# Gathering an expert's tokens from fp32 rows, with two more half row blocks of expert 0 outside the weight ring

### Which function is being tuned?

```python
def layer(h):                                   # h: 16 meta tokens and 256 tokens, 1024 wide, float32
    proj = rms_norm(h, attn_norm_w) @ w_in
    u_conv, q_lat, kv_lat, g_lin = split(proj)
    y_conv = conformer_conv(u_conv, ...)        # gated, 31 taps, layer norm, silu, @ w_pw2
    y_mla = mla(q_lat, kv_lat, ...)             # 8 heads, causal
    g = sigmoid(g_lin + gate_b).reshape(B, L, 2, D)
    h = h + (g[:, :, 0] * y_conv + g[:, :, 1] * y_mla) @ w_out
    return h + moe(rms_norm(h, ffn_norm_w), ...)

def moe(h, ...):                                # top 4 of 32 experts for each token
    gates, top_idx = softmax(top_val), top_k(h @ router_w + router_b, 4)
    for each expert e, with its rows xb and gates wb:
        g, u = split(xb @ w_gate_up[e] + b_gate_up[e])     # 1024 -> 2 * 1024
        g, u = minimum(g, 7), clip(u, -7, 7)
        act = (u + 1) * (g * sigmoid(1.702 * g))
        y[rows] += (act @ w_down[e] + b_down[e]) * wb      # 1024 -> 1024
```

### What was edited?

The rows for the gather are kept as one fp32 copy instead of three bf16 parts, and the place matrix is fp32 too, so that a gather has 8 x 2 matmuls. The steps on VectorE and ScalarE that made the parts go away. The mixed branches are laid out by token tile, and when a tile's projection is done its place takes a half row block of expert 0 (row blocks 1 and 6, besides 7 as before); row block 1's place is written over by the second tile's fp32 rows once expert 0's first piece is used, and row block 6's place is kept. The quarters of ring slots 0 and 3 that these would have held are loaded with quarters of later pieces from the start. The first two pieces loaded over expert 0's come in quarters as they come free. The scatter of the expert before the last is moved into the last down product.

```diff
 ORDER.update({down_piece(n, h): (n, GC + h) for n in range(E) for h in range(DC)})
 
 
-EARLY = {RING10: [1, 2, None], **{RING10 + i: [2 + i, None] for i in range(1, 2 * GC)}}
-EARLY_WORDS = {k: [0, 1024, 2048, 4096] if k == RING10 else [0, 2048, 4096] for k in EARLY}
+EARLY = {RING10: [1, 2, 3], RING10 + 1: [4, 5, 6, None], **{RING10 + i: [5 + i, None] for i in range(2, 2 * GC)}}
+EARLY_WORDS = {k: [(1024 * i, 1024 * i + 1024) for i in range(len(EARLY[k]))] if k < RING10 + 2 else [(0, 2048), (2048, 4096)]
+               for k in EARLY}
 AHEAD = RING10 + 3
-EARLY_WORDS[AHEAD] = [0, 2048, 3072]
+EARLY_WORDS[AHEAD] = [(0, 1024), (2048, 3072)]
 
 
 FINE = {gate_up_piece(E - 1, 2): [0, 2048, 4096], gate_up_piece(E - 1, 3): [0, 2048, 3072, 4096],
...
         idle, ones_early, diag = words(WB, SEQ), words(WB + SEQ, P), grid(WB + SEQ + P, 3, P)
 
         hT = grid(WB, KD, P)
-        mixT = grid(WB + 1024, KD, SEQ)
+        mixT = words(WB + 1024, KD * SEQ).rearrange("p (t k n) -> p t k n", t=2, k=KD)
         h1 = grid(WB + 3072, 2, D)
         at = WB + 5248
         at += D
...
         ph_first = grid(at, 2, SLOTS); at += 2 * SLOTS
         tk = words(at, 512); at += 512
 
-        def half_words(at):
-
-            return words(at, 64).bitcast(BF16).rearrange("p (t s) -> p t s", t=2)
-
         wp = [grid(at, 2, P), grid(WB + 5248, 2, P), grid(at + 256, 2, P)]; at += 512
-        ph = [half_words(at), half_words(WB + 5120), half_words(at + 64)]; at += 128
+        ph = [grid(at, 2, SLOTS)] + [rwt.rearrange("p k e -> p (k e)")[:, 2 * SLOTS * i:2 * SLOTS * (i + 1)].rearrange(
+            "p (t s) -> p t s", t=2) for i in range(2)]; at += 128
         pick = [words(at + 32 * i, 32).bitcast(BF16) for i in range(ROUND - 1)] + [words(WB + 5184, 32).bitcast(BF16)]; at += 128
         xe = [grid(at, KD, SLOTS), grid(WB + 5504, KD, SLOTS), grid(at + 512, KD, SLOTS)]; at += 1024
         sT = [grid(at, 2, P), grid(WB + 6016, 2, P), grid(at + 256, 2, P)]; at += 512
...
         PARTS = 3 * E
         staged = words(slot_at[3], 3 * D)
 
-        xn3 = words(WB, 3072).bitcast(BF16).rearrange("p (t s d) -> p t s d", t=2, s=3)
-        remains = xe[0].rearrange("p k s -> p (k s)").rearrange("p (b n) -> p b n", b=2)
+        xn = words(WB, 2 * D).rearrange("p (t j q) -> p t j q", t=2, j=KD)
         at = WB + 3072
-        first_up = words(WB + 5248, FF)
+        up_at = {1: words(WB + 1024, FF), 6: words(WB + 2048, FF), 7: words(WB + 5248, FF)}
         g_s = words(at, 512); at += 512
         aT = grid(at, 4, P); at += 512
         a_s = words(at, 512); at += 512
...
                         sp.wait_ge(S.part_used, value)
                     else:
                         sp.wait_ge(S.used, k - RING10 + 1)
-                    load(*piece_number(k), k % RING10, EARLY_WORDS[k][i:i + 2], in_early[k] if value else None)
+                    load(*piece_number(k), k % RING10, EARLY_WORDS[k][i], in_early[k] if i + 1 < len(EARLY[k]) else None)
 
             def load_pair(e, piece, slot):
 
...
                 load(*piece_number(k), k % RING10)
 
             sp.wait_ge(*piece_used["g", 3])
-            load_piece(0)
+            load(0, 0, 0, (0, 2 * FF))
+            load(0, 0, 0, (2 * FF, 3 * FF))
+            load(*piece_number(RING10), 0, (3 * FF, 4 * FF), in_early[RING10])
             sp.wait_ge(*piece_used["g", 5])
             load_piece(1)
             sp.wait_ge(*piece_used["g", 7])
...
             sp.wait_ge(S.mix_ready, 4)
             for k in (5, 6, 7):
                 load_piece(k)
-            sp.dma_start(first_up, weights_gu[0, (3 * GR + 1) * P:(3 * GR + 2) * P, FF:2 * FF]).then_inc(in_first_up, 16)
+            sp.dma_start(up_at[7], weights_gu[0, 7 * P:8 * P, FF:2 * FF]).then_inc(in_up[7], 16)
             sp.wait_ge(S.bias_step, BIAS_STEPS)
-            load(0, 3, 3, (0, 2 * FF))
-            load(0, 3, 3, (2 * FF, 3 * FF))
-            load(*piece_number(AHEAD), AHEAD % RING10, (3 * FF, 4 * FF), in_early[AHEAD])
-            for k in (8, 9):
-                sp.wait_ge(S.h1_ready, 3 if k == 8 else 5)
-                load_piece(k)
+            for j in range(GR):
+                load(0, 3, 3, (2 * j * FF, (2 * j + 1) * FF))
+                load(*piece_number(AHEAD), AHEAD % RING10, ((2 * j + 1) * FF, (2 * j + 2) * FF), in_early[AHEAD])
+            sp.wait_ge(S.h1_ready, 3)
+            load_piece(8)
+
+            def projected(part):
+                bank, turn, _ = plan[("ho",) + OUT_PARTS[part]]
+                sp.wait_ge(bank_full[bank], turn + 1)
+
+            projected(1)
+            sp.dma_start(up_at[1], weights_gu[0, P:2 * P, FF:2 * FF]).then_inc(in_up[1], 16)
+            projected(4)
+            sp.dma_start(up_at[6], weights_gu[0, 6 * P:7 * P, FF:2 * FF]).then_inc(in_up[6], 16)
+            load_piece(9)
 
             def next_pieces(ks, used=0, expert=0):
 
...
                 pe.wait_ge(S.sT_ready, n)
                 for k in range(KD):
                     for t in range(2):
-                        for part in range(3):
-                            last = mm(X[:, k * SLOTS:(k + 1) * SLOTS], xn3[:, t, part, k * P:(k + 1) * P],
-                                      ph[i][:, t, :], start=(t == 0 and part == 0), stop=(t == 1 and part == 2))
+                        last = mm(X[:, k * SLOTS:(k + 1) * SLOTS], xn[:, t, k, :], ph[i][:, t, :], start=(t == 0),
+                                  stop=(t == 1))
                 last.then_inc(S.gathered, 1)
 
             def turn(n, i):
...
                     k = GR * c + j
                     for o, b in ((0, G), (FF, U)):
                         w = slot_gu[slot][:, j, o:o + FF]
-                        if first and k == KD - 1 and o:
-                            pe.wait_ge(in_first_up, 16)
-                            w = first_up
+                        if first and k in up_at and o:
+                            pe.wait_ge(in_up[k], 16)
+                            w = up_at[k]
                         for half in range(2):
                             last = mm(b[64 * half:64 * half + 64, :], xe[i][:, k, :], channels(w, half),
                                       start=(k == 0 and first), stop=(k == KD - 1 and last_stops))
...
                     pe.wait_ge(S.built, 1)
                     turn(0, first)
                 last = gate_up_part(first, c, gu_of(0)[c], first=True, last_stops=False,
-                                    parts=[(0, 0), (0, FF)] if c == 0 else [(0, FF)])
+                                    parts=[(0, 0), (0, FF), (1, 0)] if c < 2 else [(0, FF)])
                 if c == GC - 1:
                     pe.wait_ge(S.bias_step, BIAS_STEPS)
                     last = biases(0, ROUND - 1, False)
                 last.then_inc(S.used, 1)
-            pe.wait_ge(S.split_ready, 2 * GC)
+            pe.wait_ge(S.rows_ready, 2 * GC)
             gather(1, SIDE[0])
             biases(1, 0, True)
             pe.wait_ge(S.seeded, 4)
...
                 last = down_fine(1, down_piece(E - 2, 1), j)
             last.then_inc(S.used, 1)
             pe.wait_ge(S.aT_ready, E)
-            scatter(E - 2, SIDE[-1])
             for h in range(DC):
                 for j in range(DR):
+                    if h == 0 and j == DR // 2:
+                        scatter(E - 2, SIDE[-1])
                     first = last_down(h, j, 0)
                     last = last_down(h, j, 1)
                 if h == DC - 1:
...
                 y = tk[:, E * t:E * (t + 1)]
                 f(y, y, ACT.Exp, bias=tk[:, 124 + t:125 + t]).then_inc(S.exp_done, 1)
 
-            def high_part(m):
+            def rows_part(m):
                 t, c = m // GC, m % GC
-                f(xn3[:, t, 0, 256 * c:256 * (c + 1)].rearrange("p (j q) -> p j q", j=GR), h1_rows(t, c), ACT.Copy,
-                  scale=rsh[:, t:t + 1]
-                  ).then_inc(S.hi_ready, 1)
-
-            def middle_part(m):
-                t, c = m // GC, m % GC
-                act.wait_ge(S.remains_ready, m + 1)
-                nc.scalar.copy(xn3[:, t, 1, 256 * c:256 * (c + 1)], remains[:, m % 2, :]).then_inc(S.mid_ready, 1)
+                f(xn[:, t, GR * c:GR * (c + 1), :], h1_rows(t, c), ACT.Copy, scale=rsh[:, t:t + 1]
+                  ).then_inc(S.rows_ready, 1)
 
             act.wait_ge(S.logits_ready, 2)
-            high_part(0)
-            high_part(1)
+            rows_part(0)
+            rows_part(1)
             for t in range(2):
                 for c in range(2):
                     n = 384 if t and c else 512
                     if t and c:
                         act.wait_ge(S.gathered_mid, 1)
                     nc.scalar.copy(psum[:, 2 * t + c, 0:n], h1[:, t, 512 * c:512 * c + n]).then_inc(S.seeded, 1)
-            for m in range(2 * GC):
-                middle_part(m)
-                if m + 2 < 2 * GC:
-                    high_part(m + 2)
+            for m in range(2, 2 * GC):
+                if m == GC:
```

(43 more changed lines are left out.)

### Where does the old version spend its time?

How to read it: one execution, slowest core, us unless ns; L and a number is a source line. 1 busy time by engine, 2 the same in 40 slices (tenths; PEclk the granted TensorE clock), 3 DMA queues, 4 the chain that set the end, 5 groups by cost and what they waited for, 6 DMA issues and landing times.

```text
span 1110.9 us, 14806 instructions
## 1 busy us (share of the span) xinstructions
PE 1056.3 (95%) x6243; PEld 489.1 (44%) x6243; DVE 282.3 (25%) x719; ACT 157.9 (14%) x325; POOL 29.8 (3%) x32
## 2 busy tenths in 40 slices
PE   9999999999999999979999979899798898999998
PEld 7788885543333333333333333333233333333333
DVE  2599843531111111111111111111011111111131
ACT  3453351410000000000000000000000000000011
POOL 1000053000000000000000000000000000000000
PEclk9999999999999999999999989999899999999999
DMA  9933289799999999999999999999999999999997
GB/s 299 316 109 115 93 278 411 279 422 437 428 429 436 428 434 434 431 434 434 434 439 422 441 437 425 437 424 445 432 432 434 425 439 424 432 428 432 424 421 290
DMA packets 43593, 432.25 MB, mean 389 GB/s; under 512 B 3987, under 2 KB 22750, under 8 KB 29262
## 3 DMA queue, kind: packets, MB, share of 16 engines
q1 hardware_dynamic: 43246, 431.77, 93.2%
q10 hardware_dynamic: 160, 0.07, 0.0%
q0 software_dynamic: 160, 0.04, 0.0%
HBM read 430.82 MB, written 1.05 MB: 389 GB/s over the span
## 4 chain that ended last, share of the span: by engine, by line
PE 71%; DMA 27%; ACT 1%; issue 1%; SPq 0%; DVE 0%; POOL 0%; DVEq 0%; ACTq 0%; POOLq 0%
PE psum L1035 30%; DMA arena<-in_w_gate_up 25%; PE psum L1077 14%; PE psum L804 5%; PE psum L677 3%; PE psum L980 3%; PE psum L860 3%; PE psum L1087 3%; PE psum L887 2%; DMA arena<-in_w_down 2%; PE psum L1051 1%; PE psum L987 1%; ACT arena L1470 1%; PE psum L1056 1%; PE psum L788 1%
## 5 line engine op out<-in xcount | busy, mean ns | idle before, releaser
L1035 PE MATMUL psum<-arena 128*64 128x512 f32 x2016 | 455.4, 610 | 37.5 <-DMA arena<-in_w_gate_up 28.9
L1035 PEld LDWEIGHTS psum<-arena 128*64 128x64 f32 x2016 | 151.9, 140 | 334.9 <-issue 306.5
L1077 PE MATMUL psum<-arena 128*64 128x512 f32 x960 | 211.1, 592 | 0.0
L1806 DVE TENSOR_SCALAR arena<-psum 128x512 f32<-128x512 f32 x32 | 22.2, 692 | 704.1 <-PE psum L1035 693.9
L1077 PEld LDWEIGHTS psum<-arena 128*64 128x64 f32 x960 | 67.0, 137 | 124.1 <-issue 121.3
L1457 ACT COPY arena<-psum 128x256 f32<-128x256 f32 x32 | 12.0, 374 | 547.3 <-PE psum L987 547.3
L1087 PE MATMUL psum<-arena 64*128 64x512 f32 x248 | 61.6, 614 | 7.6 <-ACT arena L1470 7.6
L804 PE MATMUL psum<-arena 128*128 128x256 f32 x256 | 59.1, 380 | 0.3 <-ACT arena L1345 0.3
L1470 ACT COPY arena<-psum 128x512 f32<-128x512 f32 x31 | 18.2, 587 | 238.0 <-PE psum L1077 236.5
L804 PEld LDWEIGHTS psum<-arena 128*128 128x128 f32 x256 | 47.6, 190 | 7.9 <-issue 1.2
L980 PE MATMUL psum<-arena 128*128 128x64 bf16 x1488 | 48.8, 191 | 2.2
(11 more groups left out here) (257 smaller groups left out, 604.8 us busy)
## 6 DMA issues: line engine op xcount, KB each, us to landing
arena<-in_w_down SPq DMA_DIRECT2D x26, 4096.0 KB, 30.9
arena<-in_w_gate_up SPq DMA_DIRECT2D x18, 4096.0 KB, 32.7
arena<-in_w_gate_up SPq DMA_DIRECT2D x19, 2048.0 KB, 34.3
arena<-in_w_gate_up SPq DMA_DIRECT2D x14, 1024.0 KB, 11.6
arena<-in_w_down SPq DMA_DIRECT2D x6, 2048.0 KB, 12.9
arena<-in_w_in SPq DMA_DIRECT2D x9, 1024.0 KB, 6.3
arena<-in_w_down SPq DMA_DIRECT2D x9, 1024.0 KB, 21.2
arena<-in_w_in SPq DMA_DIRECT2D x8, 512.0 KB, 8.7
```

Source lines behind the costliest of these rows:

```text
L1035: last = mm(b[64 * half:64 * half + 64, :], xe[i][:, k, :], channels(w, half), start=(k == 0 and first), stop=(k == KD - 1 and last_stops))
L1077: last = mm(b[64 * c:64 * c + 64, :], aT[:, j, 64 * h:64 * h + 64], slot_dn[slot][:, j, c * 512:(c + 1) * 512], start=False, stop=(h == DC ...
L1806: ts(g_s, G, LIMIT, None, ALU.min).then_inc(S.g_ready, 1)
```

### How fast was the old version?

| | |
|---|---|
| time, median of 3 runs | 1109.57 us (1107.26 to 1111.09) |
| the profiled execution's own time | 1112.72 us |
| its span | 1110.9 us |
| TensorE (PE) busy | 1056.3 us (95%) |
| weight loads (PEld) busy | 489.1 us (44%) |
| VectorE (DVE) busy | 282.3 us (25%) |
| ScalarE (ACT) busy | 157.9 us (14%) |
| DMA moved | 432.25 MB, mean 389 GB/s |
| chain that ended last | PE 71%, DMA 27% |

### What was predicted before the run?

The prediction took the weight stream to bound the kernel from about 220 us to the end. Terms of 2.4 and 0.4 us, about 2.8 us off the stream, nearly all reaching the end, gave 1106.8 us, range 1103.0 to 1110.0.

### Faster or slower?

The edit cost 1.6% of the run time.

The changed kernel takes 1126.95 us (median of 5 runs, 1126.29 to 1129.1) where the kernel before takes 1109.57: a ratio of 1.016, 95% interval 1.0142 to 1.0179, so 17.4 us slower. The profiled execution has a span of 1124.6 us, 13.7 us more than that of before; the difference is smaller than that of the medians mostly because the execution profiled before was itself a long one (1112.72 us, 3.2 over its median).

What follows compares the result with a forecast made beforehand.

Steps and rivals of the forecast that it cites:

- the gather's price: Each expert's gather on TensorE: 16 fp32 matmuls instead of 48 bf16 would cost about 0.3 us more an expert.
- The prediction's own way of ending slower: fp32 gather costs 0.8 us an expert more, late last ring releases empty the DMA queue: 1114 us; chance of slower 0.09.
- It waits for weights anyway.: TensorE during the experts: the gather's extra 0.3 us an expert should not show, since TensorE waits for weights.
- The gain in the stream: Weight stream: 2.4 us from 1.05 MB loaded in advance plus 0.4 us from finer releases, about 2.8 us.
- The hole: DMA stretch from 200 to 220 us, at 230 and 211 GB/s against 433: room for 4.2 MB, or 9.8 us.
- The work of VectorE and ScalarE that the split needed: Splitting the rows into parts on these engines: claimed off the path; no size given.
- The moved scatter: Scatter inside the last down product: claimed to change nothing before the last weights land.

### Why was the prediction wrong?

**The main cause.** A gain of 2.8 us was forecast, and the kernel became 17.4 us slower. The gather from fp32 rows takes TensorE 3.76 us an expert where the gather from three bf16 parts took 1.57, 67.7 us more in all (116.5 against 48.8). This alone makes the kernel slower: put alone into the kernel before, it cost 18.9 us (1129.93 against 1111.03 us); the changed kernel with 48 bf16 matmuls a gather took 1109.43 us against 1111.03. The rest of the change neither caused the loss nor hides a large gain.

**The step that failed: the gather's price.** The prediction took it as 0.3 us an expert, from the gather of expert 0, "1.81 us for 16" matmuls. Those 16 were records. That piece of the chain is one call for eight channel blocks of one tile, so eight matmuls, and each fp32 matmul leaves two records, one bf16 matmul one. Read so, the same row gives 0.226 us a matmul and 3.6 us for 16, close to the 3.76 us that was measured: 2.2 us an expert and not 0.3. The prediction's own way of ending slower (0.8 us an expert, TensorE releases the last ring slots late enough to empty the DMA queue, 1114 us) was the right mechanism with the wrong size, for the same reason; the queue did run dry, but early, for 4 us at 363.5 us, and not at the last slots.

The Trainium skill, "FP8 and Floating Point Precision", TensorE Precision Notes, says that true fp32 takes four passes. An estimate by that alone, 64 passes for 48 and 1.57 us, is 2.1 us; the measurement of 3.76 us decides, so passes by that count are not the whole price here. The weight loads got longer too: 192 ns a record and two records a matmul for fp32, 97 ns and one for bf16, and they were busy for 113.1 of the gathers' 116.5 us (46.0 of 48.8 before). The Trainium skill, "TensorE: Matmul & The Clock Gate", Weight-path perf modes, says that the fast weight load is on when there are 128 weights and the type is not fp32; the two durations agree with that in direction. How the price divides between passes and loads is not shown, since no run changed one without the other.

**"It waits for weights anyway."** The prediction let the gather's cost vanish in TensorE's waits for weights. They are there in the kernel before, but they are a budget that had to be compared. From 500 to 700 us TensorE idled 13.4 us, which is 2.0 us for each 29.1 us that an expert's 12.58 MB took at 432 GB/s. A cost of 0.3 us fits, 2.2 does not. In the changed kernel the wait ahead of the gate and up product fell from 37.5 to 4.5 us. The profiled executions add up: TensorE busy 48.3 us more (1104.6 against 1056.3), made of 67.7 for the gather, 15.2 less for the gate and up product (594 ns a record for 610: the granted clock, which in the kernel before was 0.50 from 790 to 795 us, right behind a wait, stays at 1.00), and 4.2 less elsewhere; idle time 34.6 us less (20.0 against 54.6); in all 13.7 us, the difference of the spans.

**Comparing periods would have misled as well.** With the fp32 gather an expert is 28.45 us of TensorE, still under its 29.1 us of stream. The kernel is slower all the same, in two places. First, while the ring is still near full, the stream can only load what TensorE has let go, and TensorE lets go later: from 220 to 400 us the stream ran at 397 instead of 432 GB/s, 14.6 us of stream. About 6 us of it the changed kernel's profiled execution had ahead by then (248 against 236 GB/s from 0 to 220 us), and TensorE's last wait for gate and up weights ended 7.3 us later (942.3 against 935.1 us). Second, behind that wait TensorE sets the pace to the end, in 182.3 instead of 175.8 us: five gathers lie there, 10.9 us longer together, less what the kernel before spends there on waits and a lower clock. A later expectation, that the time is simply the larger of the stream's floor and TensorE's whole work, failed too: with 14 and 12 of the 16 fp32 matmuls the kernel took 12.7 and 6.1 us more than the kernel before, where that rule gave 3 more and 1 to 2 less. The early rate fell in step with the gather's length (432, 409, 404, 397 GB/s for the bf16 gather of before and for 12, 14 and 16 fp32 matmuls). That this is due to the full ring is read from these stretches and their gaps; no run changed the ring to show it by itself.

**The gain in the stream.** Foreseen were 2.8 us, from bytes moved into a hole of the stream at 200 to 220 us; all of the change without the gather's price is worth 1.6 us (ratio 0.9987, interval 0.9974 to 0.9999). The sign was right and the size too large. The hole, 230 and 211 GB/s, was in part particular to that one execution: its first piece of expert 0 started at 208.41 us and took 5.35 us, at a granted clock of 0.89 from 210 to 220 us. With the loads of before and the fp32 gather, another execution started that piece at 206.65 us, took 3.65, and moved 238 and 388 GB/s at a clock of 1.00. Two executions of the changed loads with as slow a first piece (5.39 us) moved 305 and 299 GB/s from 210 to 220 us, so the slow piece alone does not make the whole hole. The changed kernel moved 282 and 369 GB/s there at 1.00, which is only 25 GB/s over 10 us, or 0.6 us of stream, more than the fp32 gather with the loads of before. These are single executions, so how the 1.6 us are made up stays open.

**What held.** The work of VectorE and ScalarE that the split needed was off the path: both engines' busy times fell by 3 to 4 us, and the change without the gather's price gained 1.6 us in all. The moved scatter did not show separately, and was not run alone.

### What carries over to other kernels?

Before a row is used as a unit price, divide its count by the calls in the source: records are not always instructions as written, and here an fp32 matmul left two. Work added to an engine that waits is free at most up to its idle time in one iteration (here 2.0 us an expert). Even below that it delays what the engine hands back, and transfers into a ring that starts full then wait early: 12 fp32 matmuls, 1.3 us more an expert, still cost 6.1 us. A hole read from one execution should be looked for in a second one before it is counted as room.

### What did the runs show of the hardware?

- An fp32 matmul of 128x128 weights on 64 columns cost 235 ns in a row of them, each with its own weights (3.76 us for 16), a bf16 one 33 ns (1.57 us for 48): 7.2 times.
- Forty-eight more bf16 matmuls an expert, in a loop body of five experts, made TensorE stop five times, 27.9 us in all, while the instruction queue moved 1.18 MB instead of 0.29; in the stretch after one such stop the granted clock was 0.50, its lower level (1.2 GHz). The kernel took 1144.06 us, although its gather (3.04 us) was shorter than the fp32 one.
- Three of the eight profiled executions of this case, that of the kernel before among them, showed a granted clock of 0.89 to 0.94 in the two stretches from 200 to 220 us and needed 5.4 us instead of 3.7 for the first piece of expert 0; the other five showed 1.00. No run isolated what sets this.
